# A hybrid decoder layer: token sums, the factor chain and the first down unit in another order

### What does this kernel compute?

```python
def rms_norm(x, g):
    return x * lax.rsqrt(jnp.mean(x * x, axis=-1, keepdims=True) + EPS) * g

def swiglu(x, w_gate, w_up, w_down):
    return (jax.nn.silu(x @ w_gate) * (x @ w_up)) @ w_down

def hybrid_layer(x, ...):          # x (1, 1024, 1024), D_FF = 2816, float32
    h = x + 0.5 * swiglu(rms_norm(x, ffn1_norm), ffn1_w_gate, ffn1_w_up, ffn1_w_down)
    u = rms_norm(h, mix_norm)
    z = u @ w_in + b_in            # queries, keys, values of two attention mixers, two gates
    ...                            # dilated attention ya, sliding-window attention yb
    merged = sigmoid(ga) * (ya @ w_branch_a) + sigmoid(gb) * (yb @ w_branch_b)
    h = h + merged @ w_out
    return h + 0.5 * swiglu(rms_norm(h, ffn2_norm), ffn2_w_gate, ffn2_w_up, ffn2_w_down)

out = rms_norm(hybrid_layer(x, ...), final_norm)
```

### What was edited?

The scaling of T1 and the making of T2 move ahead of the splits of the weight tiles of f = 1. The high parts of T1 and T3 are made between the row squares, the low parts right behind that of T2, before the steps of the loop. ROOT_STEP, where TensorE transposes the factor, moves from step 14 to step 15; the splits of weight tiles 8 to 11 move with it, that of tile 12 stays at step 16. At the end of the first feed-forward block the first 512 columns of the first down unit are split by operations of their own, counted on the semaphores op_high and op_low; the other 1,536 columns follow, their low part two products later. TensorE starts the first parts of down block 0 on the 512 columns alone, and waits for c22_done only behind them. The scaling of tile 3 moves behind the last gate.

```diff
--- before.py
+++ after.py
@@ -124,9 +124,9 @@

 FREED = [0] * OP_SLOTS + [LAST_STEP[o - OP_SLOTS] + 1 for o in range(OP_SLOTS, N_OPS)]

-ROOT_STEP = 8 * PLAIN - 2
-SPLIT_FROM = {8: ROOT_STEP - 2, 9: ROOT_STEP - 2, 10: ROOT_STEP + 1, 11: ROOT_STEP + 1, 12: 8 * PLAIN, 13: 8 * PLAIN + 1}
+ROOT_STEP = 8 * PLAIN - 1
+SPLIT_FROM = {8: ROOT_STEP - 2, 9: ROOT_STEP - 2, 10: ROOT_STEP + 1, 11: ROOT_STEP + 1, 12: ROOT_STEP + 1, 13: 8 * PLAIN + 1}
 SPLIT_AT = {step: [o for o in range(OP_SLOTS, N_OPS) if max(FREED[o], SPLIT_FROM.get(o, 8 * PLAIN + 2)) == step] for step in range(N_STEPS + 1)}

 OP_TURN = -N_OPS % OP_SLOTS
@@ -856,6 +856,11 @@
                 else:

                     act.wait_ge(*used(u - W_SLOTS))
+                if u == U_DOWN:
+                    nc.scalar.activation(wh[0][:, 0:BANK], raw_of(u)[:, 0:BANK], ACT.Copy).then_inc(op_high, 1)
+                    nc.scalar.activation(wh[0][:, BANK:], raw_of(u)[:, BANK:], ACT.Copy).then_inc(w_high, 1)
+                    return
                 nc.scalar.activation(like_raw(wh[w_slot(u)], u), raw_of(u), ACT.Copy).then_inc(w_high, 1)

             def x_high_of(k):
@@ -942,18 +947,20 @@
             block_high("B12")
             block_high("B22")
             up_copy(0)
+            sum_gain()
             for o in range(4, 8):
                 op_high_of(o)
-            sum_gain()
+            up_copy(1)
             for j in range(2):
                 row_square(j)
-            up_copy(1)
             sum_high("T2")
-            for j in range(2, ROW_TILES):
+            sum_high("T1")
+            row_square(2)
+            sum_high("T3")
+            for j in range(3, ROW_TILES):
                 row_square(j)
             act.wait_ge(row_sq, ROW_TILES)
             nc.scalar.activation(rrow[:], ssq[:], ACT.Sqrt, scale=1.0 / D_MODEL, bias=eps[:]).then_inc(row_step, 1)
-            sum_high("T1")

             def a_high_of(i):
                 if i >= DOWN_BLOCKS:
@@ -986,8 +993,6 @@

             for step in range(N_STEPS + 1):
                 f, p = PRODUCTS[step - 1] if step else (0, None)
-                if step == 8 * PLAIN:
-                    sum_high("T3")
                 if (f, p) == (PLAIN, "P1"):
                     sum_high("T4")
                 if step == ROOT_STEP:
@@ -1225,6 +1230,11 @@
             def low(u):
                 if u >= N_UNITS:
                     return
+                if u == U_DOWN:
+                    dve.wait_ge(op_high, N_OPS + 1)
+                    nc.vector.tensor_tensor(wl[0][:, 0:BANK], raw_of(u)[:, 0:BANK], wh[0][:, 0:BANK], ALU.subtract).then_inc(op_low, 1)
+                    return
                 dve.wait_ge(w_high, u - U_DOWN + 1)
                 to, whole, hi = like_raw(wl[w_slot(u)], u), raw_of(u), like_raw(wh[w_slot(u)], u)
                 nc.vector.tensor_tensor(to, whole, hi, ALU.subtract).then_inc(w_low, 1)
@@ -1299,12 +1309,14 @@
             block_low("B12")
             first_sum()
             block_low("B22")
+            token_sum("T2")
             for o in range(4, 8):
                 op_low_of(o)
-            token_sum("T2")
             token_sum("T4")
             token_sum("T3")
             sum_low("T2")
+            sum_low("T1")
+            sum_low("T3")


             def plain_gate(f, hf):
@@ -1354,10 +1366,6 @@

             for step in range(N_STEPS + 1):
                 f, p = PRODUCTS[step - 1] if step else (0, None)
-                if step == 8 * PLAIN:
-                    sum_low("T3")
-                if step == ROOT_STEP - 1:
-                    sum_low("T1")
                 if step == ROOT_STEP - 2:
                     dve.wait_ge(row_step, 1)
                     nc.vector.reciprocal(rrow[:], rrow[:]).then_inc(row_step, 1)
@@ -1403,9 +1411,11 @@
                         low(U_DOWN)
                     elif p == "P7":
                         scale_act(2)
-                        scale_act(3)
                         a_low_of(1)
+                        dve.wait_ge(w_high, 1)
+                        nc.vector.tensor_tensor(wl[0][:, BANK:], raw[RAW[U_DOWN][0]][:, BANK:], wh[0][:, BANK:], ALU.subtract).then_inc(w_low, 1)
             gated(FT - 1, 1)
+            scale_act(3)

             def down_out_of(g, ds=range(4)):

@@ -1771,7 +1781,7 @@

             def down_parts(b, parts):

-                unit_ready(U_DOWN + b // 4)
+                pe.wait_ge(op_low, N_OPS + 1)
                 pe.wait_ge(a_low, b + 1)
                 hi, lo = split_act(b)
                 for d, hf in parts:
@@ -1817,9 +1827,9 @@
                 elif p == "P7":
                     pe.wait_ge(u2_done, n + 1)
                 elif p == "P3":
-                    pe.wait_ge(c22_done, n + 1)
                     if f == FT - 1:
                         down_parts(0, ((3, 0), (3, 1), (2, 0), (1, 0), (0, 0)))
+                    pe.wait_ge(c22_done, n + 1)
                 which = {"P1": "Y", "P6": "Y", "P7": "Y", "P4": "Y", "P2": "X1", "P5": "X2", "P3": "X2"}[p]
                 block_product(bank_of(which, f), OP_AT[f, A_OF[p]], B_OF[p], p in ("P1", "P2", "P5"), p in ("P2", "P3", "P4"), n == 0)
                 if (f, p) == (PLAIN + 2, "P5"):
```

### Where does the old version spend its time?

One profiled execution on the slowest core, in us unless ns is written; L12 is line 12 of the kernel. 1 busy time (PEld: TensorE's weight loads), 2 busy tenths in 40 slices (PEclk: granted clock), 3 DMA queues, 4 the chain that ended last, 5 costly groups with the idle time before them and its releaser, 6 DMA issues.

```text
span 765.1 us, 11278 instructions; the slowest of 8 cores (760.8 to 765.1 us)
## 1 busy us (share of the span) xinstructions
PE 737.1 (96%) x4398; PEld 699.8 (91%) x4398; DVE 547.5 (72%) x679; ACT 391.4 (51%) x547; POOL 175.9 (23%) x155
## 2 busy tenths in 40 slices
PE   7988999999999999999999999999999898899996
PEld 7978999999999999899999999979999786678885
DVE  4798677777868777686546733569644789999986
ACT  5774544454444445343335433455432567697773
POOL 0064433525344352000000302379101000000000
PEclk9999999999999999999999999999999999999999
DMA  8913045445121312174211223874326599999980
GB/s 241 314 42 111 2 159 185 142 141 162 62 105 56 111 56 104 62 223 179 100 56 56 71 95 102 263 243 161 117 60 217 173 347 292 335 328 309 321 231 27
DMA packets 44124, 121.62 MB, mean 159 GB/s; under 512 B 2531, under 2 KB 27395, under 8 KB 34183
## 3 DMA queue, kind: packets, MB, share of 16 engines
q1 hardware_dynamic: 41944, 113.64, 45.2%
q0 software_dynamic: 1984, 7.25, 3.6%
q10 hardware_dynamic: 144, 0.01, 0.0%
HBM read 120.32 MB, written 7.13 MB: 167 GB/s over the span
## 4 chain that ended last, share of the span: by engine, by line
PE 48%; DVE 7%; ACT 2%; issue 1%; DVEq 0%; ACTq 0%
PE bank L1737 15%; PE bank L1738 15%; PE bank L1739 15%; DVE wl L1230 4%; PE bank L1970 1%; ACT wh L859 1%; PE bank L1957 1%; PE bank L1892 0%; DVE uTl L1645 0%; DVE square L1634 0%; ACT sp L1135 0%; PE bank L1914 0%; DVE merged L1618 0%; DVE merged_b L1610 0%; DVE hq L1627 0%
## 5 line engine op out<-in xcount | busy, mean ns | idle before, releaser
L1230 DVE TENSOR_TENSOR wl<-raw,wh 128x2048 fp32r<-128x2048 f32 x57 | 134.0, 2356 | 40.8 <-ACT wh L859 40.5
L859 ACT ACTIVATE wh<-raw 128x2048 fp32r<-128x2048 f32 x57 | 108.8, 1912 | 47.8 <-PE bank L1739 34.4
L1737 PE MATMUL bank<-xh,wh 128*128 128x352 f32 (+2 forms) x360 | 118.1, 328 | 0.0
L1738 PE MATMUL bank<-xl,wh 128*128 128x352 f32 (+2 forms) x360 | 116.9, 325 | 0.0
L1739 PE MATMUL bank<-xh,wl 128*128 128x352 f32 (+2 forms) x360 | 116.9, 325 | 0.0
L1289 DVE TENSOR_TENSOR op_l<-S_s,op_h 128x512 fp32r<-128x512 f32 x80 | 72.1, 904 | 48.3 <-ACT op_h L914 48.0
L1737 PE MATMUL bank<-B_h,op_h 128*128 128x352 f32 x304 | 99.9, 329 | 6.8 <-DVE B_l L1248 3.1
L1737 PE MATMUL bank<-T_h,op_h 128*128 128x352 f32 x320 | 103.9, 325 | 1.6 <-ACT u L1009 1.2
L1739 PE MATMUL bank<-T_h,op_l 128*128 128x352 f32 x320 | 103.1, 322 | 0.0
L1738 PE MATMUL bank<-T_l,op_h 128*128 128x352 f32 x320 | 103.0, 322 | 0.0
L1739 PE MATMUL bank<-B_h,op_l 128*128 128x352 f32 x304 | 98.3, 323 | 0.0
(11 more groups left out here) (276 smaller groups left out, 1594.9 us busy)
## 6 DMA issues: line engine op xcount, KB each, us to landing
raw<-stream SPq DMA_DIRECT2D x78, 1024.0 KB, 8.0
beside<-stream SPq DMA_DIRECT2D x16, 512.0 KB, 9.4
bias_rep<-bias_rows SPq DMA_DIRECT2D x5, 1280.0 KB
beside<-stream SPq DMA_DIRECT2D x6, 1024.0 KB, 13.5
x<-xT SPq DMA_DIRECT2D x2, 1408.0 KB, 11.9
xr<-x_rows SPq DMA_DIRECT2D x5, 512.0 KB, 15.7
x<-xT SPq DMA_DIRECT2D x7, 352.0 KB, 10.3
bias_l<-bias_rep POOLq DMA_DIRECT2D x2, 768.0 KB, 14.9
```

The source lines that it names most:

```text
L859: nc.scalar.activation(like_raw(wh[w_slot(u)], u), raw_of(u), ACT.Copy).then_inc(w_high, 1)
L1230: nc.vector.tensor_tensor(to, whole, hi, ALU.subtract).then_inc(w_low, 1)
L1737: nc.tensor.matmul(out, w[0], x_[0], start=first, stop=False, skip_group_check=True)
L1738: nc.tensor.matmul(out, w[0], x_[1], start=False, stop=False, skip_group_check=True)
```

### How long did it take before?

| what | value |
|---|---|
| device time, median of 3 runs | 768.84 us (768.79 to 770.14) |
| device time of the profiled execution | 766.87 us |
| its span on the slowest core (core 3) | 765.1 us |
| spans of all cores | 760.8 to 765.1 us, granted clock 0.994 to 0.998 |
| TensorE matmul, busy | 737.1 us (96%) |
| VectorE, busy | 547.5 us (72%) |
| ScalarE, busy | 391.4 us (51%) |
| GpSimd, busy | 175.9 us (23%) |
| TensorE busy in 0 to 40 / 40 to 62 / 62 to 315 us | 34.16 / 17.00 / 253.00 us |
| TensorE busy in 315 to 345 / 345 to 480 us | 28.31 / 135.00 us |
| TensorE busy in 480 to 600 / 600 to 765 us | 117.23 / 152.37 us |
| VectorE busy in 40 to 62 us | 21.80 us |
| share of the DMA engines in 600 to 765 us | 0.87 |

### Faster or slower?

Run time went down by 0.53%.

| what | kernel before | changed kernel |
|---|---|---|
| device time, median of the paired runs | 770.02 us | 765.44 us |
| profiled execution, its own time | 766.87 us | 765.46 us |
| its span on the slowest core | 765.1 us (core 3) | 763.7 us (core 7) |
| VectorE busy | 547.5 us | 546.8 us |

The ratio is 0.9947, with a 95% interval of 0.993 to 0.9963: the change takes 4.1 us (2.8 to 5.4). Measured again in more rounds it was 0.9944 (0.9925 to 0.9963).

What follows compares the result with a forecast made beforehand. The prediction took TensorE to bound the kernel, some of its waits coming from VectorE's backlog. Gains of 3.4 and 1.7 us, together 5.1, less 0.6 for the last stretch, gave 764.3 us, range 761.8 to 767.4.

Steps and rivals of the forecast that it cites:

- The 1.7 us at the end of the block: End of the block: a quarter of the 2.29 us subtraction suffices ahead of the c22 sum, giving back all 1.7 us.
- The 3.4 us at the first Strassen tile: Factor to first Strassen tile: two token splits, 1.68 and 1.69 us, leave VectorE's queue; c22 sum about 3.4 us sooner.
- costs nothing: Token factor: two sums on ScalarE push it 1 to 2 us later, free because it is wanted one product later.
- No other gain, since all waits hang on one queue: Up to the first c22 sum: shorter waits for rwide, gate and u only move work into the same wait; nothing added.
- The 7.6 us of waits: TensorE's waits as the forecast summed them: rwide 1.4, first gate 0.7, copy of u 1.2, c22 twice 4.3 us.
- 0.6 us taken off for the last stretch: Last stretch of the kernel: DMA is busiest there and may hold the end back a little, 0.6 us off the gain.
- The way to a slower time: T2 and the T1, T3 sums make TensorE wait for weights and factor beyond the gain: 770.5 us; slower has chance 0.06.

### Why the prediction came out right, with one term too large

**What made the kernel faster.** TensorE waited at two places for a sum on VectorE, c22, without which it may not start the Strassen product P3, and this sum stood behind other work in VectorE's queue. At the end of the first feed-forward block the change frees the sum: with that part alone the wait of 1.7 us is gone on all eight cores, the ratio to the kernel before is 0.9974, and the mean span of the cores is 1.7 us lower. Between the token factor and the first Strassen tile two token splits leave the queue: with that part alone the mean span is 1.5 us lower. The whole change takes 4.1 us, ratio 0.9947 (0.993 to 0.9963); the forecast was 764.3 us, 4.5 below the 768.84 known then, and 765.44 was measured, within 761.8 to 767.4.

**The 1.7 us at the end of the block: right, in size and cause.** The forecast said that a quarter of the unit's subtraction suffices and that all of the wait comes back. VectorE's 2.29 us subtraction is now one of 0.69 us ahead of the sum and a longer one behind it, VectorE waits 1.77 us for TensorE there, and TensorE has no wait from 300 to 345 us. Whether the shorter subtraction or the c22 wait behind the down parts did it was not tried apart. The traces allow an estimate: TensorE started the down parts 0.5 to 0.6 us behind the start of the c22 sum before and starts them 0.2 us ahead of it now, on all eight cores, so some 0.8 us of the 1.7 is the moved wait and the rest the shorter subtraction.

**The 3.4 us at the first Strassen tile: right mechanism, mis-sized.** The term was the time of the two splits, 1.68 and 1.69 us. That much did leave the queue: from the reciprocal, where VectorE's queue to the c22 sum starts, it was 23.3 us before and 19.7 after, as a mean of eight cores (from the later copy of the factor 20.3 and 16.8). The step that failed is the sentence that a factor 1 to 2 us later "costs nothing" because it is wanted one product later. That is so for TensorE. But the reciprocal, VectorE's own first step for the factor, waits for ScalarE's root; the rows that the forecast read began only at 43.17 us, and on that core the queue had run since 38.13. The changed kernel makes the high parts of T1 and T3 ahead of the root on ScalarE, so the reciprocal started at 38.4 us instead of 36.1 (37.7 when measured again). So c22 came 1.4 us sooner, or 2.3 in the second measurement, not 3.4. It is the root and not the later copy: with only the transpose one product later the copy moved from 39.1 to 41.0 us, but the reciprocal stayed at 35.9 and c22 at 59.6, against 59.4 before; with only the sums moved the reciprocal started at 37.8. Only one core was read for the forecast, the one whose factor came last: on it the factor went from 40.8 to 42.1 us and the sum came 2.6 us sooner. On the core with the earliest factor that went from 37.5 to 40.5, and the sum came 0.6 us sooner.

**No other gain, since all waits hang on one queue: held.** (The 7.6 us of waits that the forecast puts around the first Strassen tile count the 1.7 us of the end of the block too; there it is 5.9.) With the token sums moved and the factor left at its step the mean span fell by 1.4 us, with both by 1.5. With the factor alone moved the wait for rwide went and c22 came no sooner (59.6 against 59.4 us); the mean span fell by 0.6 us, which is not explained. With the whole change the waits for rwide (the spread factor that TensorE transposes), for u (a copy on ScalarE) and for the gate shrank, and the c22 wait did not: 2.6 us before, 2.4 to 3.6 after.

**0.6 us taken off for the last stretch: not found.** From TensorE's last product with the tokens that enter the mixers to the end of the core it is 171.8 us before and 171.5 after, as a mean of eight cores. The too large 3.4 and this discount partly cancel. That the total came within 0.4 us of the measured gain is in part luck: the two parts one by one give 1.7 and 1.5, or 3.2 us, and the other 0.9 of the 4.1 may be chance.

**The way to a slower time**, T2 ahead of the splits for f = 1 and the two sums ahead of the row squares, did not come about. The root did come about 2 us later, but from 20 to 40 us TensorE has no wait for weights on any core of the changed kernel, and its wait for rwide, 1.3 to 1.5 us before on three cores, is at most 0.8. The later transposes did that: with the sums moved and the transposes left where they were it was 1.1 to 2.5 us.

**What remained.** With the low part of T4 also moved behind the c22 sum the kernel took 762.61 us, ratio 0.9909 (0.9876 to 0.9942), and the c22 wait fell to 0.8 to 1.4 us; the mean span of the cores is 3.3 us below that of the changed kernel. This shows by the same lever that the queue was the cause.

### What carries over to other kernels?

When an engine's backlog sets a wait, what a change can give there is the work taken out of the queue less the delay of what the queue starts from: read both ends, on several cores, since the core that is slowest in one profile may be the one where the delay costs least. A single operation moved behind the sum that the bottleneck waits for can be worth more than its own length: here a split of 1.7 to 3.0 us brought 3.3 us of mean span, part of it through TensorE's clock (below). Where a group of parts each gives less than half a per cent, the mean over all cores tells them apart when the time of the slowest core does not.

### What did the runs show of the hardware?

**A wait of TensorE can cost twice.** The granted clock of TensorE in short stretches (window, its us, busy us of PE, PEld, DVE, ACT and POOL with counts, then PEclk, DMA share, GB/s), kernel before, core 3:

```profile
59.00:62.00 3.00, 0.36 (x3) 0.07 (x2) 3.00 (x6) 0.98 (x2) 0.50 (x2) 1.00 0.39 117
62.00:63.00 1.00, 1.00 (x6) 1.00 (x7) 1.00 (x1) 0.00 (x0) 0.92 (x2) 0.94 0.97 410
63.00:66.00 3.00, 3.00 (x12) 3.00 (x11) 2.92 (x4) 0.64 (x1) 3.00 (x2) 0.50 0.26 101
66.00:67.00 1.00, 1.00 (x7) 1.00 (x7) 1.00 (x2) 0.00 (x0) 0.92 (x2) 0.85 0.00 0
```

The changed kernel, core 7:

```profile
55.00:58.00 3.00, 0.18 (x2) 0.00 (x0) 3.00 (x5) 1.29 (x3) 0.63 (x1) 1.00 0.00 0
58.00:59.00 1.00, 0.53 (x3) 0.53 (x4) 1.00 (x2) 0.00 (x0) 0.87 (x1) 0.89 0.79 131
59.00:62.00 3.00, 3.00 (x12) 3.00 (x12) 2.63 (x2) 0.00 (x0) 2.92 (x3) 0.50 0.77 311
```

The changed kernel with the T4 split behind the c22 sum, core 5:

```profile
58.00:59.00 1.00, 0.37 (x2) 0.37 (x3) 1.00 (x3) 0.86 (x2) 0.72 (x1) 1.00 1.11 238
59.00:62.00 3.00, 3.00 (x21) 3.00 (x20) 3.00 (x2) 0.63 (x1) 2.92 (x3) 1.00 0.68 240
```

In the first two kernels TensorE stands for the c22 sum, 2.64 and 3.29 us, starts again, and within about a microsecond its granted clock is 0.50, that is 1.2 GHz instead of 2.4. The rows count 12 of its matmuls in such 3 us, against 21 at full clock in the third. Summed over such a stretch the loss is about 1.7 us. In the eight profiles kept, of eight cores each, a stretch of this kind lies between 55 and 70 us on 39 of the 51 cores whose c22 wait was 2.4 us or more (6 of 8 before, 6 of 8 after), and on none of the 13 where it was 1.6 us or less, among them all 8 with the T4 split moved. On three of the 39 it lasts twice as long and costs 3.4 us. Not every long wait brings one (cores 0 and 7 of the kernel before have none); what decides on a core is not shown. The mean granted clock rose from 0.9945 to 0.9969 with the T4 split moved; 0.0024 of 760 us, or 1.8 us as an estimate, is part of the 3.3 us that this brought. Between the kernel before and the changed kernel it did not rise (0.9947 and 0.9945 on one chip), so no share of the 4.1 us shows in it. The Trainium skill, "TensorE: Matmul & The Clock Gate", in its section on HAM oscillation, tells of the same: a wait lets the clock gate close, and the next stage starts at the lower clock. These traces agree, but for the start: TensorE ran at the full clock for up to about a microsecond first.

**VectorE and GpSimd slow each other.** On core 7 of the changed kernel the op_l subtraction of 128x512 takes 0.68 us as a median from S_s, but up to 1.8 us where GpSimd makes its weight sums. The T4 split of two 128x704 took 1.93 us before (core 3), with GpSimd at a weight sum for its first 0.4 us. In the changed kernel it took 1.68 us on core 3, where no weight sum ran beside it, and 3.02 on core 7, beside two of them; moved to 58.5 us (core 5) it took 3.72. GpSimd pays too: its first weight sum of a tile took 1.28 us at 46.62 and 1.74 at 35.01, beside token splits (core 7). The Trainium skill, "SBUF — State Buffer", section "SBUF: two separate sides", says that a VectorE operation with two SBUF inputs and a GpSimd operation that reads SBUF take turns on a shared pair of ports, so that the later one blocks. The traces agree with that in direction; no run here took the GpSimd sums away.
